# A decode state read moved from TensorE to VectorE, with the state laid out by value channel

## The chip, the cores and the metric

The kernel runs on one core of one Trainium2 chip. The metric is the device time of one execution in microseconds. Three executions of the kernel before took 1695.58, 1692.82 and 1693.93 us, so the median is 1693.93 us.

## The reference, cut to what matters

The program is two layers of a decoder. Each layer has a mixer (a pooling part, four heads of a matrix memory called mLSTM, and a gated MLP over the sequence), then a feed-forward part (dense in layer 0, eight experts with two chosen per token in layer 1), then a gate by per-layer embeddings. One pass serves 512 prompt tokens and 8 samples of one token each. Every sample brings its own matrix memory C, 128 by 128 for each of the four heads. For a sample the chunk has length one, so the memory part comes down to this (one head h, one sample b):

```python
C_new = decay[..., None, None] * C + jnp.einsum('bsh,bshk,bshv->bhkv', w_s, k, v)
n_new = decay[..., None] * n + jnp.einsum('bsh,bshk->bhk', w_s, k)
num = ...   # for one token: q times the new memory, sum over k of q[k] * C_new[k, v]
den = ...   # for one token: q times the new normaliser
h = num / jnp.maximum(jnp.abs(den), jnp.exp(-m_t))[..., None]
```

The new memory C_new is an output too, for every layer, sample and head. The change is about how `num` of the eight samples is computed.

## The kernel before, in words

Activations lie with channels on the 128 partitions and the 520 tokens (512 of the prompt, then 8 samples) along the row; `z[:, c, SEQ:TOK]` are the samples' columns of channel block c.

**The projection loop.** The first part of a layer multiplies the normalised input with `w_in` in 22 slabs, n = 0 to 21, of 128 output channels each. TensorE does 48 matmuls for a slab (`slab`, L802). A slab's weights pass through four staging slots: SyncE loads them (L466), ScalarE rounds a high part (`split`, L1309), VectorE subtracts to get the low part (`split`, L1833). VectorE takes a finished slab out of PSUM into z at L2027, and that eviction frees the PSUM pair for the slab after next. At slab n VectorE and ScalarE first split the weights of slab n + 2, VectorE then evicts slab n, and then each engine runs its share of `mixers(L, n)`, which is written between the slabs. The order on each engine is the order in which this code is written; semaphores tie the engines together.

**The heads.** Head h runs at fixed slabs: at n = 5 + 3h TensorE transposes V and K to token rows and ScalarE makes the decay matrix E; at 6 + 3h TensorE forms the scores S = K Q, and VectorE multiplies them into E (L1926) after GpSimd has masked E and made the weighted keys `kw` (L647, L658), one `kw_ready` for each of four row blocks; at 7 + 3h TensorE multiplies E with V into `nd` (L941), for which it waits on VectorE's `w_ready`, and VectorE normalises; at 8 + 3h the rows go back to channels.

**The samples' memory.** GpSimd loads the states of heads 0 and 1 into the two halves of `Cb` (k on the partitions, then sample, then v) and those of heads 2 and 3 when a half is free (L675). At n = 6 + 3h TensorE transposes the samples' V columns (L930), VectorE copies the 8 rows (L1921), GpSimd stores them to a DRAM scratch (L660) and, once they have landed, loads them back broadcast to all 128 partitions into `Ct`, 512 KB (L664). At n = 8 + 3h VectorE does three operations of 128x1024: `Ct` times the scaled keys, the state times its decay, and their sum (L1955 to L1958). GpSimd stores the new state in `store_state` (L639). TensorE reads the state in `read_state` (L879): eight products for a head, one for each sample, with a 128x128 block of `Cb` as the weights and one column of q as the moving side. It does this for heads 0, 1 and 2 at n = 10, 13 and 16 (L948), behind `nd` and the prompt's state product, and for head 3 at n = 18 (L955). ScalarE copies the results to `numS` (L1479, L1490) and squares them at n = 18 for the norm.

**GpSimd's queue.** GpSimd issues the transfers named above and computes in the same order. After the broadcast of heads 0 and 1 it drains (L667) and computes one `window` of the pooling part (L614 to L626), then stores prompt results, and only then masks E for the next head.

Lines of the profile that stand for many operations: L750 is every matmul, L1828 every VectorE `tensor_tensor`, L1831 every `scalar_tensor_tensor`, L1307 every ScalarE copy. `region_y` holds most mixer buffers, `region_b` holds `Cb` and `Ct`.

Of the kernel before, what the change touches and what calls it, by code (L numbers as in the profile page):

```python
# [30 lines left out]
P = 128  # L31
# [66 lines left out]
def build(nc, A, O):  # L98
    ctx = ExitStack()
    with ctx:  # L100
# [146 lines left out]
        vs, a = view(ry, a, 2, P)  # L247
# [4 lines left out]
        Ct, a = view(rb, a, NB, P)  # L252
        assert a <= 2 * (FCH - DC) * TOK
# [90 lines left out]
        def two(ap):  # L344
# [5 lines left out]
        vrows = nc.dram_tensor("vrows", (DEPTH, H, NB, DH), f32).ap()  # L350
# [19 lines left out]
        gate_l1, gate_lf, gate_scan, gate_g, gate_em = (sem(s) for s in  # L370
                                                        ("gate_l1", "gate_lf", "gate_scan", "gate_g", "gate_em"))
# [10 lines left out]
        vs_ev, vs_st, ct_in, cn_ready, cq_done = (  # L382
            sem(s) for s in ("vs_ev", "vs_st", "ct_in", "cn_ready", "cq_done"))
# [146 lines left out]
        def _(pool):  # L530
# [29 lines left out]
            for L in range(DEPTH):  # L560
# [20 lines left out]
                if L == 0:  # L581
                    for dst, src in small:
# [3 lines left out]
                pool.wait_ge(gate_l1, L + 1)  # L586
# [5 lines left out]
                pool.tensor_tensor(tsm[:, :], rows[:, R_F, SEQ:TOK], m0[:, L, :], ALU.add).then_inc(gate_lf, 1)  # L592
# [6 lines left out]
                                   ALU.subtract).then_inc(gate_g, 1)  # L599
# [33 lines left out]
                pool.wait_ge(gate_g, L + 1)  # L633
# [7 lines left out]
                for h in range(H):  # L641
# [106 lines left out]
        def _(pe):  # L748
# [130 lines left out]
            def read_state(L, h, out):  # L879

                pe.wait_ge(cn_ready, H * L + h + 1)
                for b in range(NB):
                    last = mm(out[:, b:b + 1], Cb[:, h % 2, b], z[:, Z_Q + 3 * h, SEQ + b:SEQ + b + 1])
                last.then_inc(cq_done, 1)

            def mixers(L, n):

                if n == 4:
                    pe.wait_ge(gate_em, L + 1)
# [33 lines left out]
                if h is not None:  # L923
                    hn = H * L + h
                    pe.wait_ge(kv_ev, hn + 1)
                    if hn:
                        pe.wait_ge(hr, hn)
                    for i, o in enumerate((aux[:, 1, :], aux[:, 2, 0:384], aux[:, 0, 0:256], aux[:, 0, 256:384])):
                        if i == 2:
                            nc.tensor.transpose(aux[0:NB, 0, 384:512], z[:, Z_V + 3 * h, SEQ:TOK], ident)  # L930
                        mm(o, z[:, Z_K + 3 * h, i * P:(i + 1) * P], z[:, Z_Q + 3 * h, i * P:SEQ]).then_inc(s_ready, 1)

                h = head_of(n, 7)
                if h is not None:
# [12 lines left out]
                    if h:  # L947
                        read_state(L, h - 1, aux[:, 1, 132:140])  # L948
# [4 lines left out]
                if n == 18:  # L953
                    pe.wait_ge(hr, H * (L + 1))
                    read_state(L, H - 1, aux[:, 0, 0:NB])  # L955
# [349 lines left out]
        def _(act):  # L1305
# [107 lines left out]
            def mixers(L, n):  # L1413

                if n == 0:
# [10 lines left out]
                    nc.scalar.activation(rows[:, R_EM], rows[:, R_EM], ACT.Ln, bias=one[0:H]).then_inc(gate_l1, 1)  # L1426
                if n == 3:
                    act.wait_ge(gate_g, L + 1)
# [7 lines left out]
                    last.then_inc(gate_em, 1)  # L1436
# [27 lines left out]
                if h is not None:  # L1464
# [12 lines left out]
                    if h:  # L1477
                        act.wait_ge(cq_done, H * L + h)
                        cp(numS[:, h - 1, :], aux[:, 1, 132:140])  # L1479
# [8 lines left out]
                if n == 18:  # L1488
                    act.wait_ge(cq_done, H * (L + 1))
                    cp(numS[:, H - 1, :], aux[:, 0, 0:NB])  # L1490
                    act.drain()
# [334 lines left out]
        def _(dve):  # L1826
# [59 lines left out]
            def mixers(L, n):  # L1886
# [5 lines left out]
                if n == 1:  # L1892
                    dve.wait_ge(gate_lf, L + 1)
# [20 lines left out]
                if h is not None:  # L1914
                    hn = H * L + h
                    for i, o in enumerate((aux[:, 1, :], aux[:, 2, 0:384], aux[:, 0, 0:256], aux[:, 0, 256:384])):
                        if i == 2:
                            dve.wait_ge(s_ready, TT * hn + TT)
                            if hn >= 2:
# [537 lines left out]
```

## Time and profile before

| | |
|---|---|
| median of three executions | 1693.93 us (1692.82 to 1695.58) |
| the profiled execution's own time | 1693.99 us |
| its span, first to last instruction | 1692.3 us |
| TensorE busy | 1629.4 us, 96% |
| VectorE busy | 697.8 us, 41% |
| ScalarE busy | 558.5 us, 33% |
| GpSimd busy | 249.9 us, 15% |
| mean granted TensorE clock | 0.978 |

The projection loop with the mixers of layer 0 runs from about 12 to 206 us of the span and that of layer 1 to about 918 us; the experts fill most of what is behind 1019 us. In the timeline a TensorE row gives the time from the first matmul's start to the last one's modelled end, so neighbouring rows overlap by up to 0.25 us; what a group of matmuls costs its engine is read from its start to the start of the next row. An fp32 product shows as two matmul records.

### The profile page before, as it was taken

What the parts mean: (1) busy time and instruction counts of PE and PEld (TensorE: products, weight loads), DVE (VectorE), ACT (ScalarE), POOL (GpSimd) and SP (SyncE); (2) the same over time, 40 slices, a digit from 0 to 9 for tenths busy, and PEclk for the clock granted to TensorE, in tenths of its full rate; (3) what the DMA queues carried; (4) which work ended last, traced back from release to release, by engine and by line L of the source; (5) the groups of instructions that cost most, each with busy time, mean ns of one, the idle gap of its engine ahead of it and who ended that gap; (6) DMA issues with size and microseconds to landing.
All of it is one profiled execution on the core that took longest, in us unless ns stands there. A gap on an engine that the chain in (4) does not pass through costs nothing. (4 is left out here: it accounts for less than half of the span.)

```text
span 1692.3 us, 29795 instructions
## 1 busy us (share of the span) xinstructions
PE 1629.4 (96%) x12582; PEld 1534.0 (91%) x12582; DVE 697.8 (41%) x1071; ACT 558.5 (33%) x950; POOL 249.9 (15%) x323
## 2 busy tenths in 40 slices
PE   7999999999999997989999989999999999999988
PEld 6999998999999996989999869898898989989978
DVE  3564635443244434555555351413314133142355
ACT  5232644222122324343226341413313133131252
POOL 5662301000000002116421030000000000002010
PEclk9999999999999999999999969999999999999999
DMA  5355452232233321413452426787787877879112
GB/s 175 89 85 136 133 179 62 88 94 101 80 89 98 110 77 51 123 58 90 116 108 96 162 100 205 247 272 279 224 298 243 278 277 227 294 237 357 69 52 89
DMA packets 73064, 260.03 MB, mean 154 GB/s; under 512 B 10152, under 2 KB 10672, under 8 KB 72928
## 3 DMA queue, kind: packets, MB, share of 16 engines
q1 hardware_dynamic: 59760, 219.51, 40.1%
q0 software_dynamic: 13184, 38.79, 8.1%
q8 instruction: 91, 1.49, 0.4%
q14 instruction: 29, 0.24, 0.1%
HBM read 237.19 MB, written 21.31 MB: 153 GB/s over the span
## 5 line engine op out<-in xcount | busy, mean ns | idle before, releaser
L750 PE MATMUL lin<-h_hi,whi 128*128 128x260 f32 x1616 | 430.5, 288 | 23.8 <-DVE h_lo L1831 23.6
L750 PE MATMUL lin<-h_lo,whi 128*128 128x260 f32 x1616 | 422.5, 283 | 0.0
L750 PEld LDWEIGHTS lin<-h_hi,whi 128*128 128x128 f32 x1616 | 306.7, 190 | 34.2 <-issue 28.3
L750 PE MATMUL lin<-h_hi,wlo 128*128 128x260 f32 x1616 | 326.4, 284 | 0.0
L750 PEld LDWEIGHTS lin<-h_lo,whi 128*128 128x128 f32 x1616 | 306.3, 190 | 0.3
L750 PE MATMUL lin<-zreg,wreg 128*128 128x160 f32 x2048 | 284.3, 301 | 1.7 <-issue 1.7
L750 PEld LDWEIGHTS lin<-zreg,wreg 128*128 128x128 f32 x2048 | 280.7, 191 | 4.8 <-issue 4.7
L750 PEld LDWEIGHTS lin<-h_hi,wlo 128*128 128x128 f32 x1616 | 249.9, 189 | 0.0
L1828 DVE TENSOR_TENSOR wlo<-wreg,whi 128x1024 fp32r<-128x1024 f32 (+1 forms) x140 | 182.3, 1304 | 86.6 <-ACT whi L1307 86.6
L1307 ACT ACTIVATE whi<-wreg 128x1024 fp32r<-128x1024 f32 (+1 forms) x140 | 151.6, 1089 | 72.2 <-DMA wreg<-in_ffn_w_down 26.7
L1828 DVE TENSOR_TENSOR region_b<-zreg,lin 128x160 f32<-128x160 f32 x88 | 28.3, 321 | 321.0 <-PE lin L750 321.0
L1668 ACT ACTIVATE zreg<-lin 128x160 f32<-128x160 f32 x88 | 26.6, 303 | 313.8 <-PE lin L750 313.8
L1828 DVE TENSOR_TENSOR zreg<-lin,zreg 128x520 f32<-128x520 f32 x79 | 55.1, 697 | 151.3 <-PE lin L750 145.8
L558 POOL TENSOR_TENSOR x<-x,zreg 128x520 f32<-128x520 f32 x16 | 27.0, 1685 | 575.8 <-DVE zreg L1831 575.8
L750 PE MATMUL lin<-zreg,ring_more 128*128 128x160 f32 x768 | 108.9, 302 | 0.0
L750 PEld LDWEIGHTS lin<-zreg,ring_more 128*128 128x128 f32 x768 | 106.9, 192 | 0.0
L750 PE MATMUL aux<-dw,whi 128*128 128x512 f32 x308 | 101.5, 400 | 0.0
L750 PE MATMUL lin<-gu_hi,whi 128*128 128x260 f32 x352 | 92.0, 283 | 0.0
L750 PE MATMUL lin<-gu_lo,whi 128*128 128x260 f32 x352 | 91.9, 282 | 0.0
L1828 DVE TENSOR_TENSOR dw<-wreg,dw 128x1024 fp32r<-128x1024 f32 x56 | 67.9, 1222 | 23.6 <-PE aux L750 21.6
L725 POOL DMA_DIRECT2D yslot<-zreg x7 | 3.9, 561 | 486.8 <-DVE ys L2162 486.8
L1828 DVE TENSOR_TENSOR zreg<-zreg,lin 128x520 f32<-128x520 f32 x30 | 20.9, 697 | 123.6 <-PE lin L750 122.2
(349 smaller groups left out, 2446.3 us busy)
## 6 DMA issues: line engine op xcount, KB each, us to landing
wreg<-in_moe_w_gate SPq DMA_DIRECT2D x64, 512.0 KB, 5.2
wreg<-in_moe_w_up SPq DMA_DIRECT2D x64, 512.0 KB, 5.9
wreg<-in_moe_w_down SPq DMA_DIRECT2D x56, 512.0 KB, 4.5
wreg<-in_w_in_slabs SPq DMA_DIRECT2D x44, 512.0 KB, 4.1
ring_more<-in_moe_w_gate SPq DMA_DIRECT2D x24, 512.0 KB, 4.6
ring_more<-in_moe_w_up SPq DMA_DIRECT2D x24, 512.0 KB, 4.5
wreg<-in_ffn_w_gate SPq DMA_DIRECT2D x22, 512.0 KB, 3.5
wreg<-in_ffn_w_up SPq DMA_DIRECT2D x22, 512.0 KB, 3.5
```

Source lines behind the costliest of these rows:

```text
L558: pool.tensor_tensor(x[:, c], x[:, c], ut[:, 1], ALU.add).then_inc(x_pool, 1)
L725: pool.dma_start(yslot[e * CAP:e * CAP + P, :], ys0).then_inc(y_stored, 16)
L750: return nc.tensor.matmul(out, lhsT, rhs, start=start, stop=stop)
L1307: return nc.scalar.activation(out, in_, ACT.Copy, **k)
L1668: nc.scalar.activation(sg2[:, i % 2], lin[:, (e * 2 * FCH + 2 * i) % 4, 0:CAP], ACT.Silu).then_inc(act_out, 1)
L1828: return nc.vector.tensor_tensor(out, a, b, op)
```

## The change: what it does

The state is laid out with v on the partitions, then sample, then k (the host transposes the input and the output of the kernel, outside the device time). `read_state` is gone from TensorE. In its place VectorE multiplies the new state by q, broadcast to all partitions (128x1024), and sums along k for each sample (128x1024 to 128x8), straight into `numS`: `state_out`, for heads 0, 1 and 2 one slab after the state's update, behind the scores' products of the next head (n = 9, 12, 15), and for head 3 right behind its update (n = 17).

For that k and q, not v, are transposed to rows (two small transposes for a head, not one), copied together, stored together, and broadcast by two transfers of 512 KB into `kq_all`, a single buffer; so GpSimd waits for the `state_out` of the head before (`cq_done`) ahead of the two broadcasts. The update multiplies the broadcast k by the scaled values `vws`, which VectorE makes in one more small operation. TensorE's first `nd` products wait for three score blocks, not two, since the q rows lie in a part of PSUM that `nd` uses. Five gate semaphores become three, with the same waits in the same places.

```diff
-            def read_state(L, h, out):
-
-                pe.wait_ge(cn_ready, H * L + h + 1)
-                for b in range(NB):
-                    last = mm(out[:, b:b + 1], Cb[:, h % 2, b], z[:, Z_Q + 3 * h, SEQ + b:SEQ + b + 1])
-                last.then_inc(cq_done, 1)
...
                     for i, o in enumerate((aux[:, 1, :], aux[:, 2, 0:384], aux[:, 0, 0:256], aux[:, 0, 256:384])):
+                        if i == 1:
+                            nc.tensor.transpose(aux[0:NB, 2, 384:512], z[:, Z_Q + 3 * h, SEQ:TOK], ident)
                         if i == 2:
-                            nc.tensor.transpose(aux[0:NB, 0, 384:512], z[:, Z_V + 3 * h, SEQ:TOK], ident)
+                            nc.tensor.transpose(aux[0:NB, 0, 384:512], z[:, Z_K + 3 * h, SEQ:TOK], ident)
...
-                        pe.wait_ge(w_ready, TT * hn + max(t, 1) + 1)
+                        pe.wait_ge(w_ready, TT * hn + max(t, 2) + 1)
...
-                    pool.wait_ge(vs_ev, hn + 1)
-                    pool.dma_start(vrows[L, h], vs[0:NB, h % 2]).then_inc(vs_st, 16)
+                    pool.wait_ge(kq_ev, hn + 1)
+                    pool.dma_start(kqrows[L, h].rearrange("r b k -> b r k"), kq[0:NB]).then_inc(kq_st, 16)
                     if h:
                         store_state(h - 1)
-                    pool.wait_ge(vs_st, 16 * (hn + 1))
-                    pool.dma_start(Ct[:, :, :].rearrange("p b v -> p (b v)"),
-                                   vrows[L, h].rearrange("b v -> (b v)").partition_broadcast(P)).then_inc(ct_in, 16)
+                    pool.wait_ge(kq_st, 16 * (hn + 1))
+                    if h == 0:
+                        pool.wait_ge(m_out, 32 * (L + 1))
+                    if hn:
+                        pool.wait_ge(cq_done, hn)
+                    for r, landed in enumerate((k_in, q_in)):
+                        pool.dma_start(kq_all[:, r].rearrange("p b k -> p (b k)"),
+                                       kqrows[L, h, r].rearrange("b k -> (b k)").partition_broadcast(P)).then_inc(landed, 16)
                     if h < 2:
                         pool.drain()
                         window(2 + h)
...
-                    if h:
-                        act.wait_ge(cq_done, H * L + h)
-                        cp(numS[:, h - 1, :], aux[:, 1, 132:140])
...
+                    stt(vws[:, h, :], z[:, Z_V + 3 * h, SEQ:TOK], QS, dcs[:, h, 2, :], ALU.mult, ALU.mult)
...
+                def state_out(h):
+
+                    hn = H * L + h
+                    dve.wait_ge(q_in, 16 * (hn + 1))
+                    dve.drain()
+                    tt(Ct[:, :, :], Cb[:, h % 2], kq_all[:, 1], ALU.mult)
+                    dve.drain()
+                    nc.vector.tensor_reduce(numS[:, h, :], Ct[:, :, :], AXX, ALU.add).then_inc(cq_done, 1)
+
+                h = head_of(n, 9)
+                if h is not None and h < H - 1:
+                    state_out(h)
+
                 h = head_of(n, 8)
                 if h is not None:
                     hn = H * L + h
-                    dve.wait_ge(ct_in, 16 * (hn + 1))
+                    dve.wait_ge(k_in, 16 * (hn + 1))
...
-                    tt(Ct[:, :, :], Ct[:, :, :], kws[:, h, :].rearrange("p (b a) -> p b a", a=1).to_broadcast(across), ALU.mult)
+                    tt(Ct[:, :, :], kq_all[:, 0], vws[:, h, :].rearrange("p (b a) -> p b a", a=1).to_broadcast(across), ALU.mult)
                     tt(old, old, dcs[:, h, 1, :].rearrange("p (b a) -> p b a", a=1).to_broadcast(across), ALU.mult)
                     dve.drain()
                     tt(old, old, Ct[:, :, :], ALU.add).then_inc(cn_ready, 1)
+                    if h == H - 1:
+                        state_out(h)
```

On TensorE, at n = 10 of layer 0, from the prompt's state product of head 1 to the first matmuls of slab 11, the rows were:

```order
L750 MATMUL aux<-region_y 128x129 [waits kw_ready]
L750 MATMUL aux<-region_y 128x129 x3
L750 MATMUL aux<-zreg,region_b 128x1 [waits cn_ready]
L750 MATMUL aux<-zreg,region_b 128x1 x7
L750 MATMUL lin<-h_hi,whi 128x260 [waits pair_free1,lo_done]
L750 MATMUL lin<-h_lo,whi 128x260
```

and in the changed kernel, at the same place, with its own line numbers, they are:

```order
L756 MATMUL aux<-region_y 128x129 [waits w_ready]
L756 MATMUL aux<-region_y 128x129 x3
L756 MATMUL aux<-region_y 128x129 [waits kw_ready]
L756 MATMUL aux<-region_y 128x129 x3
L756 MATMUL lin<-h_hi,whi 128x260 [waits pair_free1,lo_done]
L756 MATMUL lin<-h_lo,whi 128x260
```

The eight products with `region_b` (the state) as weights are gone, and slab 11 follows the prompt's state product directly.

On VectorE, at n = 9 of layer 0, from the eviction of slab 9 to that of slab 10, the rows were:

```order
L1828 TENSOR_TENSOR zreg<-lin,zreg 128x520 [waits r_ready,pe_slab]
L1831 SCALAR_TENSOR_TENSOR region_y<-aux,region_y 128x512 [waits s_ready,kw_ready]
L1831 SCALAR_TENSOR_TENSOR region_y<-aux,region_y 128x384 [waits s_ready,kw_ready]
L1921 COPY region_y<-aux 8x128 [waits s_ready]
L1831 SCALAR_TENSOR_TENSOR region_y<-aux,region_y 128x256 [waits kw_ready]
L1831 SCALAR_TENSOR_TENSOR region_y<-aux,region_y 128x128 [waits kw_ready]
L1831 SCALAR_TENSOR_TENSOR region_y<-zreg,region_y 128x8
L1828 TENSOR_TENSOR wlo<-wreg,whi 128x1024 [waits hi_done]
L1828 TENSOR_TENSOR zreg<-lin,zreg 128x520 [waits r_ready,pe_slab]
```

and in the changed kernel they are:

```order
L1821 TENSOR_TENSOR zreg<-lin,zreg 128x520 [waits r_ready,pe_slab]
L1824 SCALAR_TENSOR_TENSOR region_y<-aux,region_y 128x512 [waits s_ready,kw_ready]
L1824 SCALAR_TENSOR_TENSOR region_y<-aux,region_y 128x384 [waits s_ready,kw_ready]
L1914 COPY region_y<-aux 8x256 [waits kq_st,s_ready]
L1824 SCALAR_TENSOR_TENSOR region_y<-aux,region_y 128x256 [waits kw_ready]
L1824 SCALAR_TENSOR_TENSOR region_y<-aux,region_y 128x128 [waits kw_ready]
L1824 SCALAR_TENSOR_TENSOR region_y<-zreg,region_y 128x8 x2
L1821 TENSOR_TENSOR region_b<-region_b,region_y 128x1024 [waits q_in]
L1949 TENSOR_REDUCE region_y<-region_b 128x8
L1821 TENSOR_TENSOR wlo<-wreg,whi 128x1024 [waits hi_done]
L1821 TENSOR_TENSOR zreg<-lin,zreg 128x520 [waits r_ready,pe_slab]
```

The product and the sum of head 0 now stand behind the score products and ahead of the split of slab 12's weights (`wlo`) and the eviction of slab 10.

On GpSimd, behind head 1's last `kw` (n = 9 of layer 0), the rows were:

```order
L660 DMA vrows<-region_y 8x128 [waits vs_ev]
L639 DMA out_new_C_sample<-region_b 128x1024 [waits cn_ready]
L664 DMA region_b<-vrows 128x1024 [waits vs_st]
L614 TENSOR_TENSOR region_c<-region_c 128x2x512
L621 TENSOR_TENSOR region_y<-region_c,const 64x16
```

and in the changed kernel they are:

```order
L661 DMA kqrows<-region_y 8x2x128 [waits kq_ev]
L640 DMA out_new_C_sample<-region_b 128x1024 [waits cn_ready]
L670 DMA region_y<-kqrows 128x1024 [waits cq_done,kq_st]
L670 DMA region_y<-kqrows 128x1024
L615 TENSOR_TENSOR region_c<-region_c 128x2x512
L622 TENSOR_TENSOR region_y<-region_c,const 64x16
```

One more broadcast stands ahead of the pooling window, and the first of the two now also waits for VectorE's `cq_done`.

## Rows read from the trace of the kernel before

**Rows 1.** The page: its span and its busy times, us (share) xinstructions

```profile
span 1692.3 us, 29795 instructions
...
PE 1629.4 (96%) x12582; PEld 1534.0 (91%) x12582; DVE 697.8 (41%) x1071; ACT 558.5 (33%) x950; POOL 249.9 (15%) x323
```

**Rows 2.** TensorE's waits, 55 to 206 us: who <- whom, us, times, longest

```profile
PE lin L750 <- DVE y_lo L1828: 0.3, 1, 0.3
```

**Rows 3.** TensorE's timeline, n = 10 and 18: start, us, line, out<-in, xcount

```profile
106.55 1.84 PE L750 MATMUL aux<-zreg,region_b 128*128 128x1 f32 x16
108.26 0.37 PE L750 MATMUL lin<-h_hi,whi 128*128 128x260 f32 x1
...
174.41 1.84 PE L750 MATMUL aux<-zreg,region_b 128*128 128x1 f32 x16
176.11 2.31 PE L750 MATMUL aux<-region_y,const 128*128 128x512 f32 x8
```

**Rows 4.** TensorE's instructions that read region_b: ns min/median/max, first and last start

```profile
L750 PE MATMUL aux<-zreg,region_b x128: 164/250/251, 106.6 to 888.4; 128*128 128x1 f32 x128
```

**Rows 5.** TensorE's timeline, the small transpose at n = 9

```profile
96.92 0.27 PE L930 MATMUL aux<-const,zreg 128*8 128x128 f32 x1
97.03 0.38 PE L750 MATMUL aux<-zreg 128*128 128x256 f32 x1
```

**Rows 6.** VectorE's timeline, n = 9: in brackets the idle time before and what ended it

```profile
95.62 0.70 DVE L1828 TENSOR_TENSOR zreg<-lin,zreg 128x520 f32<-128x520 f32 x1 [1.48 <-PE lin L750]
...
97.89 0.28 DVE L1921 COPY region_y<-aux 8x128 f32<-8x128 f32 x1
...
98.62 0.15 DVE L1831 SCALAR_TENSOR_TENSOR region_y<-zreg,region_y 128x8 f32<-128x8 f32 x1
98.70 1.21 DVE L1828 TENSOR_TENSOR wlo<-wreg,whi 128x1024 fp32r<-128x1024 f32 x1
103.63 0.70 DVE L1828 TENSOR_TENSOR zreg<-lin,zreg 128x520 f32<-128x520 f32 x1 [3.73 <-PE lin L750]
```

**Rows 7.** VectorE's sums along rows (L1941): ns min/median/max

```profile
L1941 DVE TENSOR_REDUCE region_y<-zreg x8: 677/687/689, 81.5 to 873.0; 128x4 f32<-128x512 f32 x8
```

**Rows 8.** GpSimd's timeline, heads 1 and 2 (n = 9 to 12)

```profile
98.46 0.56 POOL L660 DMA_DIRECT2D vrows<-region_y  x1 [1.23 <-DVE region_y L1921]
...
104.75 0.53 POOL L664 DMA_DIRECT2D region_b<-vrows  x1 [5.17 <-DMA vrows<-region_y]
110.31 3.00 POOL L614 TENSOR_TENSOR region_c<-region_c 128x1024 f32<-128x1024 f32 x1 [5.02 <-issue]
...
123.53 0.60 POOL L658 TENSOR_SCALAR region_y<-region_y 128x128 f32<-128x128 f32 x1
```

**Rows 9.** TensorE's timeline, `nd` and the prompt's state product at n = 13

```profile
130.38 3.29 PE L750 MATMUL aux<-region_y 128*128 128x129 f32 x28
```

**Rows 10.** Two lines' transfers: the issues, and us from issue to landing

```profile
L664 POOL DMA_DIRECT2D region_b<-vrows x8: 532/542/592, 78.6 to 867.9; - x8
...
DMA to landing us min/median/max: 3.7/4.6/5.2
...
L675 POOL DMA_DIRECT2D region_b<-in_state_C_t x4: 546/552/558, 119.0 to 849.6; - x4
...
DMA to landing us min/median/max: 11.2/11.4/12.0
```

**Rows 11.** All transfers by line: count, KB each, median us to landing

```profile
out_new_C_prompt<-region_y POOLq DMA_DIRECT2D x8, 64.0 KB, 2.2
```

**Rows 12.** VectorE's timeline, n = 17 and 18 of layer 0

```profile
169.03 2.35 DVE L1828 TENSOR_TENSOR region_b<-region_b,region_y 128x1024 f32<-128x1024 f32 x2
171.45 1.23 DVE L1828 TENSOR_TENSOR region_b<-region_b 128x1024 f32<-128x1024 f32 x1
...
180.62 1.43 DVE L1831 SCALAR_TENSOR_TENSOR zreg<-zreg,cols,region_y 128x520 f32<-128x520 f32 x2 [5.32 <-ACT region_y L1500]
```

More of the change, by code:

```diff
@@ L246, in build @@
         gsm, a = view(ry, a, 2, NB)
-        vs, a = view(ry, a, 2, P)
+        vws, a = view(ry, a, H, NB)
+        kq, a = view(ry, a, 2, P)
         assert a <= 2 * DC * TOK
@@ L252, in build @@
         Ct, a = view(rb, a, NB, P)
+        kq_all, _ = view(ry, 0, 2, NB, P)
         assert a <= 2 * (FCH - DC) * TOK
@@ L369, in build @@
         sg_ok, gt_ok = sem("sg_ok"), sem("gt_ok")
-        gate_l1, gate_lf, gate_scan, gate_g, gate_em = (sem(s) for s in
-                                                        ("gate_l1", "gate_lf", "gate_scan", "gate_g", "gate_em"))
+        gate_act, gate_pool, gate_scan = (sem(s) for s in ("gate_act", "gate_pool", "gate_scan"))
         lay_in = sem("lay_in")
@@ L381, in build @@
         C_st = sem("C_st")
-        vs_ev, vs_st, ct_in, cn_ready, cq_done = (
-            sem(s) for s in ("vs_ev", "vs_st", "ct_in", "cn_ready", "cq_done"))
+        kq_ev, kq_st, k_in, q_in, cn_ready, cq_done = (
+            sem(s) for s in ("kq_ev", "kq_st", "k_in", "q_in", "cn_ready", "cq_done"))
         kv_t, kv_ev, gb_ready, e_ready, e_mask, s_ready, w_ready = (
@@ L584, in _ @@
                     pool.wait_ge(w_small, 16 * len(small))
-                pool.wait_ge(gate_l1, L + 1)
+                pool.wait_ge(gate_act, 2 * L + 1)
                 pool.tensor_scalar(rows[:, R_F], rows[:, R_F], 0.0, None, ALU.min)
@@ L591, in _ @@
                 pool.memset(rows[:, R_A], 0.0)
-                pool.tensor_tensor(tsm[:, :], rows[:, R_F, SEQ:TOK], m0[:, L, :], ALU.add).then_inc(gate_lf, 1)
+                pool.tensor_tensor(tsm[:, :], rows[:, R_F, SEQ:TOK], m0[:, L, :], ALU.add).then_inc(gate_pool, 1)
                 pool.wait_ge(gate_scan, L + 1)
@@ L954, in mixers @@
                     pe.wait_ge(hr, H * (L + 1))
-                    read_state(L, H - 1, aux[:, 0, 0:NB])
                     pe.wait_ge(g_sq, 2 * L + 2)
@@ L1425, in mixers @@
                     act.drain()
-                    nc.scalar.activation(rows[:, R_EM], rows[:, R_EM], ACT.Ln, bias=one[0:H]).then_inc(gate_l1, 1)
+                    nc.scalar.activation(rows[:, R_EM], rows[:, R_EM], ACT.Ln, bias=one[0:H]).then_inc(gate_act, 1)
                 if n == 3:
-                    act.wait_ge(gate_g, L + 1)
+                    act.wait_ge(gate_pool, 2 * L + 2)
                     nc.scalar.activation(rows[:, R_EM], rows[:, R_M], ACT.Exp, scale=-1.0)
@@ L1435, in mixers @@
                                   rows[:, R_EM:R_A + 1, SEQ:TOK], scale=ident[0:H, h:h + 1])
-                    last.then_inc(gate_em, 1)
+                    last.then_inc(gate_act, 1)
                 if n == 4:
@@ L1918, in mixers @@
                             dve.wait_ge(s_ready, TT * hn + TT)
-                            if hn >= 2:
-                                dve.wait_ge(vs_st, 16 * (hn - 1))
-                            nc.vector.tensor_copy(vs[0:NB, h % 2], aux[0:NB, 0, 384:512]).then_inc(vs_ev, 1)
+                            if hn:
+                                dve.wait_ge(kq_st, 16 * hn)
+                            nc.vector.tensor_copy(kq[0:NB], aux[0:NB, 0:3:2, 384:512]).then_inc(kq_ev, 1)
                         dve.wait_ge(kw_ready, TT * hn + i + 1)
@@ L2423 @@
             "state_n_t": np.asarray(inputs["state_mlstm_n"]).transpose(0, 3, 2, 1),
-            "state_C_t": np.asarray(inputs["state_mlstm_C"]).transpose(0, 2, 3, 1, 4),
+            "state_C_t": np.asarray(inputs["state_mlstm_C"]).transpose(0, 2, 4, 1, 3),
             "gmlp_ws_t": np.asarray(inputs["gmlp_ws"]).transpose(0, 3, 1, 2),
@@ L2450 @@
     out["new_pool_sample"] = np.concatenate([old[:, :, :PST - 1], tail[:, PST:, None]], axis=2)
-    out["new_C_sample"] = out["new_C_sample"].transpose(0, 3, 1, 2, 4)
+    out["new_C_sample"] = out["new_C_sample"].transpose(0, 3, 1, 4, 2)
     out["new_n_sample"] = out["new_n_sample"].transpose(0, 3, 2, 1)
```

14 lines of the change are left out of this document (5 added, 9 removed).

## The prediction

> **What bounds the kernel now.** I read the page first: TensorE is busy for 1629.4 of 1692.3 us, every other engine for at most 41% [rows 1]. Then TensorE's waits in the stretch that the change touches, the projection loop with the mixers of layer 0 from 55 to 206 us. The reader should see one row, 0.3 us in 151 us [rows 2]; layer 1's stretch, 765 to 918 us, gives that same single row. So in this loop TensorE never stands still, every matmul in its queue lengthens the run, and other engines only matter once they make TensorE wait. Then the timelines of TensorE, VectorE and GpSimd around one head, to see what the change takes from the first and how much room the other two have.
>
> **What it removes from TensorE.** Eight groups of eight state products go, 128 records in all [rows 4], since an fp32 product shows as two. The group at n = 10 starts at 106.55 and slab 11 starts at 108.26: 1.71 us. The group at n = 18 starts at 174.41 and the next product at 176.11: 1.70 us [rows 3]. The groups at n = 13 and 16 repeat n = 10, and layer 1 repeats layer 0, so it is 6 x 1.71 + 2 x 1.70 = 13.66 us. From above, the rows' own 1.84 us gives 8 x 1.84 = 14.7 us.
>
> **What it adds to TensorE.** One small transpose for each head and layer. The one that exists starts at 96.92 and the next product at 97.03, so 0.11 us each and 8 x 0.11 = 0.88 us; from above its whole record, 0.27 us, gives 2.2 us [rows 5]. The later `w_ready` (three score blocks, not two) costs nothing: VectorE is through with all four at 98.6 and TensorE comes to `nd` only one slab later, at about 103.4 (slab 10's eviction, at 103.63, marks that slab's end) [rows 6].
>
> **What it adds to VectorE.** A product of 128x1024 like the add in the update, 1.23 us [rows 12]; a sum over 1024 elements a row, which the trace does not show. The sum over 512 takes 0.69 us [rows 7], so it lies between 0.69 (if the length cost nothing) and 1.38 us (in proportion); I take 1.35, near the proportional end, since VectorE's other operations go by length too: 0.70 us for 520 elements [rows 6], 1.23 for 1024 [rows 12]. With the wider copy (0.28 us for 128 elements, so at most 0.28 more), one more operation of 0.15 us [rows 6] and the drains, some 3.0 us a head. At n = 9 VectorE stands idle for 3.73 us in front of slab 10's eviction [rows 6]; n = 12 repeats that. So the work fits and 0.7 us are left. If that cover goes, slab 10's eviction is late, but the eviction frees PSUM for slab 12, and TensorE comes to that a slab later, about 6 us. Queued behind `state_out` on VectorE are that split and that eviction, nothing else. At n = 17 the update of head 3 (2.35 + 1.23 us) is followed by 2.6 us more; VectorE later stands idle for 5.32 us waiting for ScalarE [rows 12]. ScalarE's square then comes some 1 us before the means it goes with, which TensorE now makes 1.7 us sooner. I cost VectorE's part at nothing.
>
> **What it adds to GpSimd and the transfers.** GpSimd waits until the stored rows have landed, issues the broadcast at 104.75, and its drain holds the window until 110.31 [rows 8], which is 5.56 us and just over the longest landing of this transfer, 5.2 us [rows 10]: the drain waits for the landing. With two broadcasts of 512 KB the window starts when the second has landed. A transfer of 64 KB takes 2.2 us [rows 11] and one of 512 KB takes 4.6 us (3.7 to 5.2) [rows 10], so the second should land about 2.4 us behind the first, and the pair 7.0 to 7.6 us after its first issue; the bounds are 5.2 + 0.54 = 5.7 us (side by side) and 2 x 5.2 = 10.4 us (one behind the other, both slow). What hangs on it: the window, then head 2's masked E and `kw`, of which the last ends at 124.13 [rows 8], then VectorE's score products at n = 12, then TensorE's `nd` at n = 13. That starts at 130.38 before [rows 9] and would start at 130.38 - 1.71 + 3 x 0.11 = 129.0. The third block, which `nd` waits for, is ready some 0.5 us before that last `kw` plus 0.4 us of product, so at about 124.0 with the landing at 5.2 us. TensorE therefore waits from a pair of 5.2 + 129.0 - 124.0 = 10.2 us on. At 7.6 us there are 2.6 us to spare. The new `cq_done` wait on the first broadcast is free: `state_out` of head 0 ends at about 98.8 + 2.7 = 101.5, and the stored rows land at 104.6 anyway.
>
> **The sum.** 13.66 - 0.88 = 12.8 us off the profiled execution's 1693.99 us (span 1692.3 us and 1.7 around it) is 1681.2 us. That execution stands 0.06 us from the median of 1693.93, so nothing is shifted. ScalarE loses eight small copies and their waits, which are off the path. Everything behind the loop waits for TensorE and moves with it.
>
> **Rivals.**
>
> *It gives part back through GpSimd's lateness.* If the pair lands at its upper bound and the stored rows land later too, `nd` waits at n = 13. For: at 98.70 VectorE runs a 1.21 us operation right behind the store's issue at 98.46, and GpSimd then waits 5.17 us for 4 KB [rows 6, 8]; in the changed kernel the new product and sum, 2.6 us, run at that very point. If such an operation holds the transfer back, the broadcasts start up to 2.6 us later, the limit for the pair falls from 10.2 to 7.6 us, and a pair of 10.4 us makes TensorE wait 2.8 us in each layer: 1681.2 + 5.6 = 1686.8 us. Against: the slow landing of the store can have other causes, such as what else is in the queue, and even so a pair at 7.0 to 7.6 us passes.
> The Trainium skill, "SBUF — State Buffer", section "SBUF: two separate sides", has a rule that speaks for this rival: while a VectorE operation in a two-port mode holds the port pair that it shares with GpSimd, GpSimd cannot write the descriptors of a transfer it issued, and the transfer waits (for operations with two SBUF inputs, as the product is, the page has the lock only against GpSimd operations that read SBUF). [...]
>
> *Slower: the broadcasts land as late as the state's own load.* That load, also 512 KB through GpSimd's queue in this stage, takes 11.2 to 12.0 us [rows 10]. VectorE waits for k in the middle of its in-order queue, ahead of the next split, eviction and score products; and since `kq_all` is single, a late `state_out` delays the next head's broadcast, so the lateness goes round: VectorE, GpSimd, transfer, VectorE. Followed through layer 0 with a pair of 14 us: `nd` at n = 13 is 3.8 us late, k of head 2 arrives about 12 us after VectorE wants it and `nd` at n = 16 is some 5.5 us late, and `state_out` of head 3 makes the norms at n = 19 some 3 us late. That is 12.3 us a layer, 24.6 in all: 1705.8 us. With 12 us it is about 6.5 us a layer, which eats the 12.8 gained; the mechanism decides from there. Against: the broadcast is contiguous and lands in 3.7 to 5.2 us today [rows 10].
>
> *Nothing moves.* The products could fill time in which TensorE would have waited anyway; then slab 11 would start at 108.26 as before, and the time stays near 1694. Against: slab 11's weights are split by 99.9 (98.70 + 1.21 is already slab 12's) and its PSUM pair was evicted at 96.3 [rows 6], so nothing holds slab 11 back.
>
> **Chances.** All hidden, 1681.2 us: 0.74. Part given back, 1683 to 1690 us: 0.16. Nothing moves: 0.06. Slower: 0.04. The likeliest case alone spans 1693.99 - 14.7 + 0.9 = 1680.2 to 1693.99 - 13.66 + 2.2 = 1682.5 us, and about 1 us of scatter on either side, from the spread of the three executions (1692.82 to 1695.58). The range goes from 1679 to 1687 us, which takes in the first rival's 1686.8. Two kernels can be told apart here from about 0.2%, 3.4 us. Faster by more than that holds the first case and nearly all of the second: 0.89. Within it: 0.07. Slower: 0.04.
>
> **What would show it.** TensorE should go from the prompt's state product straight to the next slab, with no wait in its list for the loop, and the loop of each layer should be 6.4 us shorter. VectorE should show a product of about 1.2 us and a sum of about 1.35 us at n = 9, 12, 15 and 17, with 0.5 to 1 us idle left in front of slab 10's eviction. GpSimd's window should start 7 to 8 us after the first broadcast's issue. I am wrong if TensorE shows waits for `nd` (on VectorE's products), for `lo_done` or for the norms at n = 19, or if VectorE waits for k at n = 11, 14 or 17.

## The result, and the profile after

Four executions of the changed kernel took 1678.52, 1676.88, 1672.08 and 1679.38 us, median 1677.70; four of the kernel before, beside them, 1693.38 us. The ratio is 0.9903 with an interval of 0.9890 to 0.9917, so 15.7 us less (14.1 to 18.6). Forecast were 12.8 us less, 1681.2 us, with a range from 1679 to 1687: the time lies 1.3 us below it.

The page of the changed kernel's profiled execution (1678.52 us), beside [rows 1]:

```profile
span 1676.7 us, 29598 instructions
...
PE 1614.9 (96%) x12462; PEld 1519.3 (91%) x12462; DVE 717.7 (43%) x1095; ACT 557.5 (33%) x942; POOL 252.8 (15%) x331
```

TensorE has 120 records fewer: the 128 of the state products are gone, and 8 of the small transposes are new. VectorE is 20 us busier. TensorE's waits from 55 to 200 us, against [rows 2], are one row as before:

```profile
PE lin L756 <- DVE y_lo L1821: 0.3, 1, 0.3
```

TensorE's timeline at n = 10 and n = 18, against [rows 3]: start, us, line, tiles, count.

```profile
104.19 3.29 PE L756 MATMUL aux<-region_y 128*128 128x129 f32 x28
107.24 0.37 PE L756 MATMUL lin<-h_hi,whi 128*128 128x260 f32 x1
...
170.03 1.02 PE L756 MATMUL aux<-region_y,const 128*128 128x512 f32 x2
```

Slab 11 follows `nd` and the prompt's state product directly, 3.05 us after their start. In before, this row of the same products stands ahead of the reads' row in [rows 3]; slab 11 came 108.26 - 103.43 = 4.83 us after their start:

```profile
103.43 3.29 PE L750 MATMUL aux<-region_y 128*128 128x129 f32 x28
```

To see what the loop itself gained, take one mark at either end that both kernels have: the first transposes of the gates at n = 4 and the first product of the means at n = 18. The first mark is this row, of before and of the changed kernel; the second is 176.11 in [rows 3] and 170.03 above.

```profile
55.66 0.41 PE L891 MATMUL aux<-const,rows 4*128 4x4 f32 x4
```
```profile
56.21 0.41 PE L890 MATMUL aux<-const,rows 4*128 4x4 f32 x4
```

That is 120.45 us before and 113.82 us after, 6.63 us less. Layer 1 gives 120.44 us (768.06 to 888.50) and 113.82 us (762.54 to 876.36). Forecast were 6.4 us a layer. So the loops hold 13.25 of the 15.7 us.

VectorE at n = 9, against [rows 6], with the idle time in brackets:

```profile
98.65 0.41 DVE L1914 COPY region_y<-aux 8x256 f32<-8x256 f32 x1
...
99.82 1.23 DVE L1821 TENSOR_TENSOR region_b<-region_b,region_y 128x1024 f32<-128x1024 f32 x1
101.12 1.22 DVE L1949 TENSOR_REDUCE region_y<-region_b 128x8 f32<-128x1024 f32 x1
...
104.39 0.70 DVE L1821 TENSOR_TENSOR zreg<-lin,zreg 128x520 f32<-128x520 f32 x1 [0.92 <-PE lin L756]
```

The product and the sum fill the gap in front of slab 10's eviction; 0.92 us of 3.73 are left (forecast 0.7). At n = 17 the wait for ScalarE shrinks likewise, from 5.32 us in [rows 12] to 1.81 us:

```profile
174.46 1.43 DVE L1824 SCALAR_TENSOR_TENSOR zreg<-zreg,cols,region_y 128x520 f32<-128x520 f32 x2 [1.81 <-ACT region_y L1493]
```

GpSimd for heads 1 and 2, against [rows 8], and where its lateness arrives, VectorE's score products at n = 12, `nd` at n = 13 (against [rows 9]) and the update at n = 14:

```profile
99.36 0.62 POOL L661 DMA_DIRECT2D kqrows<-region_y  x1 [0.29 <-DVE region_y L1914]
...
107.97 1.06 POOL L670 DMA_DIRECT2D region_y<-kqrows  x2 [7.43 <-DMA kqrows<-region_y]
115.54 3.00 POOL L615 TENSOR_TENSOR region_c<-region_c 128x1024 f32<-128x1024 f32 x1 [6.50 <-issue]
...
128.84 0.60 POOL L659 TENSOR_SCALAR region_y<-region_y 128x128 f32<-128x128 f32 x1
```
```profile
126.86 1.40 DVE L1824 SCALAR_TENSOR_TENSOR region_y<-aux,region_y 128x512 f32<-128x512 f32 x2 [4.62 <-POOL region_y L659]
128.17 0.40 DVE L1914 COPY region_y<-aux 8x256 f32<-8x256 f32 x1
128.53 0.42 DVE L1824 SCALAR_TENSOR_TENSOR region_y<-aux,region_y 128x256 f32<-128x256 f32 x1
```
```profile
129.46 3.29 PE L756 MATMUL aux<-region_y 128*128 128x129 f32 x28
```
```profile
146.06 1.22 DVE L1821 TENSOR_TENSOR region_b<-region_y 128x1024 f32<-128x1024 f32 x1 [6.65 <-DMA region_y<-kqrows]
```

The window starts 7.57 us after the first broadcast's issue. The third score block is ready at 128.53 + 0.42 = 128.95, and `nd` starts at 129.46 without a wait: 0.5 us of cover were left in this execution. At n = 14 VectorE stood idle for 6.65 us until k had landed, and TensorE did not wait for it.

The rest lies behind the loops. From the second mark of layer 1 to the end of the span the profile shows 803.75 us before and 800.36 us after, 3.39 us less; ahead of the first mark and between the loops it shows 1.11 us more. Part of the 3.39 us is TensorE's wait for the rows that the last gather brings, in before and in the changed kernel:

```profile
PE aux L1114 <- DVE zreg L2188: 3.4, 1, 3.4
```
```profile
PE aux L1112 <- DVE zreg L2197: 2.2, 1, 2.2
```

And one stretch of each right behind that wait (columns: stretch, its length, busy time and count of TensorE, its weight loads, VectorE, ScalarE and GpSimd, granted clock, DMA share, GB/s):

```profile
1569.00:1572.40 3.40, 3.40 (x15) 3.40 (x14) 0.00 (x0) 0.00 (x0) 0.00 (x0) 0.50 0.07 23
```
```profile
1555.30:1558.70 3.40, 3.40 (x27) 3.40 (x26) 1.24 (x2) 0.00 (x0) 0.00 (x0) 1.00 0.15 60
```

In before the clock was granted at half, 1.2 GHz, for 3.4 us behind a wait of 3.4 us, and 15 matmul records ran where 27 run in the changed kernel at the full 2.4 GHz. The shorter wait gives 1.2 us, and this stretch an estimated 1.5 us (12 of 27 records in 3.40 us); a half-clock stretch in the router of 34.1 us in place of 37.5 us goes with them. Are they part of the change, or do they differ from execution to execution? That was the open question.

### The profile page after: what moved, and what is told of

Same layout as the page of the kernel before. It is cut to its first block and busy times, and to the rows that moved or that the text cites. A ratio compares the mean times of both kernels' runs of the same rounds, so it can differ in the third digit from the quotient of the medians.

```text
span 1676.7 us, 29598 instructions
## 1 busy us (share of the span) xinstructions
PE 1614.9 (96%) x12462; PEld 1519.3 (91%) x12462; DVE 717.7 (43%) x1095; ACT 557.5 (33%) x942; POOL 252.8 (15%) x331
## 5 line engine op out<-in xcount | busy, mean ns | idle before, releaser
L1821 DVE TENSOR_TENSOR region_b<-zreg,lin 128x160 f32<-128x160 f32 x88 | 28.2, 321 | 319.6 <-PE lin L756 319.6
```

The lines of the kernel that those rows point to most:

```text
L1821: return nc.vector.tensor_tensor(out, a, b, op)
```

## Experiments

Two theories: A, the change is worth what the loops show, and what lies behind them differs with the execution; B, the time behind the loops belongs to the change (the layout, VectorE's or GpSimd's work, or the earlier time itself).

**1. The changed kernel again (no edit).**

> The changed kernel, unedited, timed again beside the kernel before. The gain was 15.7 us where 12.8 were forecast: the two projection loops show 13.5 us of it in the traces, and the rest lies behind them, in a shorter wait for a gather and one half-clock stretch of 3.4 us that is missing near 1569 us. Theory A (the rest belongs to single executions: transfers and clock stretches fall differently each time): over more executions the medians differ by 13.2 to 14 us, the profiled loops again give 13.3 to 13.6 us, and the half-clock stretch behind the gather comes and goes in both kernels. Theory B (the rest belongs to the change): the medians differ by 15 to 16 us again and the stretch is always missing in the changed kernel.

Measured: 1680.0 us (five executions, 1678.24 to 1680.69) against 1693.14 us (seventeen), ratio 0.9924 (0.9911 to 0.9936): 13.1 us, just under what theory A expected and well under theory B's 15 to 16. The loops in the trace are 113.82 and 113.82 us again. The wait for the gather was only this:

```profile
PE aux L1112 <- DVE zreg L2197: 0.2, 1, 0.2
```

The stretch behind it ran at full clock, but another one, which the kernel before and the first trace of the changed kernel do not have, was at half:

```profile
1601.10:1604.50 3.40, 3.40 (x13) 2.92 (x12) 2.36 (x2) 0.60 (x1) 0.00 (x0) 0.50 0.01 2
```

Its stretch in the router is 37.5 us long, as in before, and from the second mark of layer 1 to the end it takes 800.09 us. That fits A: the same program shows another wait and other stretches.

**2. The reads back on TensorE, into columns that nobody reads.**

```diff
+            def read_again(L, h, out):
+                pe.wait_ge(cn_ready, H * L + h + 1)
+                for b in range(NB):
+                    last = mm(out[:, b:b + 1], Cb[:, h % 2, b], z[:, Z_Q + 3 * h, SEQ + b:SEQ + b + 1])
+                last.then_inc(again, 1)
...
+                    if h:
+                        read_again(L, h - 1, aux[:, 1, 132:140])
```

(with head 3's at n = 18; ScalarE's copy and GpSimd's load into the same half of `Cb` wait for `again`, as they waited for the reads before.)

> The changed kernel with the eight groups of eight state products back on TensorE at their old places, into unused PSUM columns that nobody reads, and ScalarE's old wait for them; VectorE and GpSimd keep all their new work. If TensorE's queue alone set the gain, the loops get 8 x 1.71 to 8 x 1.80 = 13.7 to 14.4 us longer again and the whole is 0.9 us above the kernel before (the eight small transposes). Theory A for the rest of the gain: median 0 to 1.5 us above the kernel before. Theory B, if the rest comes from the new layout or from VectorE's and GpSimd's new work: 1 to 2.5 us below the kernel before. If the rest comes only with the shift in time, both fall together and this run does not tell them apart.

Measured: 1693.11 us (eleven) against 1693.14, ratio 1.0003 (0.9994 to 1.0012); the expected 0.9 us more lies inside the interval. The whole gain is gone, with VectorE and GpSimd doing all their new work. The loops are 120.88 us: 7.06 above the changed kernel, so a group costs 7.06 / 4 = 1.765 us, and 0.43 above the kernel before, so a small transpose costs 0.11 us. The trace has no half-clock stretch behind the gather either, and what lies behind the loops takes 799.89 us, so neither comes with the gain. Theory B, as far as it blames the new layout or the new work, asked for 1 to 2.5 us less than before; the interval ends at 1.0 us less.

**3. Before, with one product for each head in place of eight** (the samples all read the state of sample 0).

```diff
-                for b in range(NB):
-                    last = mm(out[:, b:b + 1], Cb[:, h % 2, b], z[:, Z_Q + 3 * h, SEQ + b:SEQ + b + 1])
-                last.then_inc(cq_done, 1)
+                mm(out, Cb[:, h % 2, 0], z[:, Z_Q + 3 * h, SEQ:TOK]).then_inc(cq_done, 1)
```

> The kernel before with one state product for each head in place of eight (the state of sample 0 for all samples): seven of eight products leave TensorE, and nothing is added on VectorE, GpSimd or the queues. A product is two records, so 8 x (1.71 to 1.80) x 7/8 = 12.0 to 12.6 us go. Theory A: median 12 to 13 us below the kernel before. Theory B, if what lies behind the loops gains with the shift in time whatever made it: 14 to 15 us below.

Measured: 1680.67 us, ratio 0.9929 (0.9917 to 0.9942), 12.5 us less; the loops are 114.25 us, 2 x 6.2 = 12.4 us less. With nothing of the change on VectorE, on GpSimd or in the layout, the products taken off TensorE bring their own price and no more: seven eighths of 8 x 1.765 = 14.1 us are 12.4 us. Behind the loops it takes 800.13 us here, so the short time there does not need the new layout or the new work; by experiment 2 it does not need the earlier time either.

**4. Product and sum twice on VectorE.**

```diff
-                    tt(Ct[:, :, :], Cb[:, h % 2], kq_all[:, 1], ALU.mult)
-                    dve.drain()
-                    nc.vector.tensor_reduce(numS[:, h, :], Ct[:, :, :], AXX, ALU.add).then_inc(cq_done, 1)
+                    for _ in range(2):
+                        tt(Ct[:, :, :], Cb[:, h % 2], kq_all[:, 1], ALU.mult)
+                        dve.drain()
+                        last = nc.vector.tensor_reduce(numS[:, h, :], Ct[:, :, :], AXX, ALU.add)
+                        dve.drain()
+                    last.then_inc(cq_done, 1)
```

> The changed kernel with the product and the sum of each head done twice on VectorE (2.45 us more for each head). At n = 9 VectorE was idle for 0.92 us in front of slab 10's eviction, so the eviction comes some 1.6 us late, which TensorE needs only a slab (6 us) later. If VectorE's part is hidden, as forecast: within 1 us of the changed kernel, except at n = 17, where the norms of the samples may come 2.5 us later (0 to 2 us a layer). If VectorE's part is on the path: 2 x 4 x 1.6 = 13 us or more slower than the changed kernel.

Measured: 1679.71 us (1679.10 to 1685.62), ratio 0.9928 (0.9915 to 0.9942), the same as the changed kernel. At n = 9 VectorE now evicts slab 10 with no idle time in front, later than it could:

```profile
102.68 1.22 DVE L1950 TENSOR_REDUCE region_y<-region_b 128x8 f32<-128x1024 f32 x1
103.99 1.22 DVE L1821 TENSOR_TENSOR wlo<-wreg,whi 128x1024 fp32r<-128x1024 f32 x1
105.13 0.69 DVE L1821 TENSOR_TENSOR zreg<-lin,zreg 128x520 f32<-128x520 f32 x1
```

TensorE's waits in the loop are 0.7 us in all and the loops 114.03 and 113.82 us. VectorE's part is hidden with room for as much again.

**5. The pair late.** The broadcasts are sent twice, the second time when the first pair has landed.

```diff
+                    for r in range(2):
+                        pool.dma_start(kq_all[:, r].rearrange("p b k -> p (b k)"),
+                                       kqrows[L, h, r].rearrange("b k -> (b k)").partition_broadcast(P)).then_inc(ahead_in, 16)
+                    pool.wait_ge(ahead_in, 32 * (hn + 1))
                     for r, landed in enumerate((k_in, q_in)):
```

> The changed kernel with the two broadcasts of each head sent twice, the second time (the one that VectorE waits for) only when the first pair has landed. The pair took 7.2 us at heads 0 and 1 of the changed kernel, so k and q should now be there some 14 to 15 us after the first issue, and GpSimd's window starts that much later. This is the price and the case of the forecast's slower rival. By its working with 14 us: TensorE waits 3.8 us for nd at n = 13, 5.5 us at n = 16 and 3 us at n = 19, 12.3 us a layer, so 24.6 us above the changed kernel (1680.0 + 24.6 = 1704.6 us). By the spare of 2.6 us that the forecast gave the pair at n = 13 the wait there would be about 14.5 - 10.2 = 4.3 us; but in the changed kernel's trace the last kw of head 2 ended at 129.44 us and nd started at 129.46 us, so the spare may be gone and the wait there up to 7 us: then 30 us or more in all. If GpSimd's lateness mattered less than the rival says: under 10 us.

Measured: 1708.17 us, ratio 1.0087 (1.0073 to 1.0101) to the kernel before, 28.2 us above experiment 1. GpSimd and TensorE in layer 0:

```profile
113.13 1.06 POOL L670 DMA_DIRECT2D region_y<-kqrows  x2 [7.77 <-DMA kqrows<-region_y]
120.71 1.05 POOL L674 DMA_DIRECT2D region_y<-kqrows  x2 [6.52 <-DMA region_y<-kqrows]
128.61 2.43 POOL L615 TENSOR_TENSOR region_c<-region_c 128x1024 f32<-128x1024 f32 x1 [6.85 <-issue]
```
```profile
140.71 5.95 PE L760 MATMUL aux<-region_y 128*128 128x129 f32 x28 [11.29 <-DVE region_y L1828]
```

The pair is there 15.5 us after the first issue, and `nd` at n = 13 waits 11.29 us; with layer 1 it is the first of these rows. The second is a new wait at n = 19 of layer 0, behind the stretch between the two marks: TensorE waits 2.0 us for ScalarE and the norms:

```profile
PE aux L760 <- DVE region_y L1828: 17.1, 2, 11.3
...
PE aux L760 <- ACT region_y L1497: 2.0, 1, 2.0
```

The loops are 127.96 and 122.24 us, 14.1 and 8.4 us longer. The clock was at half from 132.4 for 13.7 us, during that wait and most of `nd` behind it, which took 5.95 us in place of 3.29. With the wait at n = 19 that makes 24.6 us; the rest of the 28.2 us lies mainly behind layer 1's loop, where this trace takes 805.48 us to the end. So the slower rival was real in kind, and that its size came out (24.6 us for a pair of 14 us) is luck: the loops cost 16.2 and 8.4 us and not 12.3 each, nearly all of the waiting is at n = 13 and none at 16, and half clock adds to it.

**6. Product and sum one slab later**, behind the evictions of slabs 10, 13 and 16.

```diff
-                h = head_of(n, 9)
+                h = head_of(n, 10)
                 if h is not None and h < H - 1:
                     state_out(h)
```

(the call then stands ahead of VectorE's share of `nd`.)

> The changed kernel with state_out of heads 0 to 2 one slab later on VectorE: behind the eviction of slab 10, 13 and 16 in place of ahead of the split. It tests what made the k and q rows' store land late (8.34 us at head 1 and 8.56 us at head 2 of the changed kernel, 6.01 and 7.67 us before). If VectorE's product and sum behind the store hold it back (the rival of the forecast), the stores at heads 1 and 2 land after 5 to 6 us again in both layers. If it is the queue or the larger store, they keep 5 to 8.6 us. The time: within 1 us of the changed kernel, as TensorE does not wait for any of it; up to 3 us more if the later cq_done makes the broadcasts, and with them nd at n = 13, late.

Measured: 1678.89 us, ratio 0.9920 (0.9908 to 0.9932), within the scatter of the changed kernel. The stores are not earlier; head 1's:

```profile
100.40 0.62 POOL L661 DMA_DIRECT2D kqrows<-region_y  x1
109.31 1.07 POOL L670 DMA_DIRECT2D region_y<-kqrows  x2 [7.72 <-DMA kqrows<-region_y]
```

The answer for the store's line, least, median and greatest of eight, here, in the changed kernel and in before:

```profile
DMA to landing us min/median/max: 2.9/3.9/9.0
```
```profile
DMA to landing us min/median/max: 1.8/5.0/8.6
```
```profile
DMA to landing us min/median/max: 1.6/4.4/7.7
```

In this run product and sum come only 5.8 us behind the store's issue, and head 1's store lands as late: 8.4 us after its issue, against 8.3 us in the changed kernel and 6.0 us in before. Experiments 1 and 9 show the other half: with product and sum right behind it, head 1's store landed after 5.0 and 5.5 us. So they do not decide it. What makes the store late was not found.

**7 and 8. TensorE's waits filled, in both kernels.** Products of constants into free PSUM, 0.5 us each, ahead of waits that half-clock stretches follow: the norm behind the output projection, the first chunks of layer 1 and of the embeddings' gate, the router, the last gather and the last norm.

```diff
+            def fill(out, n):
+                for _ in range(n):
+                    mm(out[:, 0:HALF], ident, const[:, 0:HALF])
...
                 mean_of_sum(5 * L + 1)
+                fill(aux[:, 3], 6 if L else 9)
...
+                        if t == TT - 1:
+                            fill(aux[:, 3], 5)
                         pe.wait_ge(cb_b, t + 1)
```

> The kernel before with products of constants that nobody reads (128x260 in fp32, 0.5 us each) put into TensorE's waits that lie ahead of its half-clock stretches: the norms behind the output projections, the first chunks of layer 1 and of the embeddings' gate, the router, the last gather, the last norm; 39 + 22 products in all. If the half-clock stretches come from TensorE standing idle there, the stretches at 254, 674, 732, 985 and 1569 us get shorter or go, and the time falls by 5 to 25 us (half of the busy time at half clock, about 70 us in all, is the upper bound); if products outlast the waits, up to 10 us are lost. For the question of the study: beside the next run it shows what the change is worth when the clock is steadier.

> The changed kernel with the same products in the same waits. Theory A (the rest of the first gain lay in waits and clock stretches that differ from execution to execution): the difference to the filled kernel before is the loops' share, 13.2 to 13.7 us, with less scatter. Theory B (the rest belongs to the change through the clock): the difference falls to 13 us or below only if the stretches go, and is 15 to 16 us if they stay.

Measured: before filled 1686.96 us (1685.32 to 1688.41), ratio 0.9967 (0.9955 to 0.9978), 6.1 us below before, near the lower end of what was expected; changed and filled 1673.38 us (1672.06 to 1673.87), ratio 0.9887 (0.9872 to 0.9901). Between the two lie 13.58 us. Stretches of experiment 1 and then of experiment 8:

```profile
240.00:260.00 20.00, 14.55 (x103) 12.53 (x101) 14.88 (x20) 11.56 (x18) 5.05 (x3) 0.83 0.11 32
650.00:680.00 30.00, 22.83 (x194) 19.13 (x195) 11.58 (x16) 12.16 (x22) 14.21 (x19) 0.89 0.27 82
973.00:1004.00 31.00, 28.32 (x108) 22.84 (x106) 13.04 (x53) 14.58 (x17) 9.66 (x10) 0.50 0.37 138
1590.00:1625.00 35.00, 28.39 (x222) 24.52 (x222) 22.43 (x34) 20.51 (x36) 6.73 (x4) 0.90 0.16 47
```
```profile
240.00:260.00 20.00, 17.60 (x137) 14.86 (x137) 14.88 (x20) 11.68 (x19) 5.08 (x3) 1.00 0.13 41
650.00:680.00 30.00, 27.09 (x227) 22.60 (x227) 12.09 (x17) 14.57 (x24) 13.90 (x19) 1.00 0.28 82
973.00:1004.00 31.00, 29.24 (x99) 24.07 (x100) 10.82 (x29) 12.50 (x15) 10.85 (x12) 0.50 0.43 159
1590.00:1625.00 35.00, 31.16 (x261) 26.31 (x262) 20.24 (x28) 18.54 (x32) 6.74 (x4) 1.00 0.13 43
```

With the waits filled, the granted clock stays full in three of the four stretches; in the router it stays at half, and so it does at the very end of the span. In all, 31.8 and 31.6 us of the span are at half clock in the two filled traces, against 75.5 us in before, 75.3 us in experiment 1 and 60.7 us in experiment 6. With most of what varies gone, the change is worth its loops' share, 13.24 us in these two traces. Changed and filled is the fastest kernel here, 5.5 us below experiment 6 and 19.7 us below the kernel before on the same chip.

**9. The changed kernel a third time (no edit).**

> The changed kernel, unedited, a third time. The first comparison gave 15.7 us (four executions each, interval 13.9 to 18.6 us by its ratio), the second 13.1 us (five against seventeen, 10.8 to 15.1 us); the loops in the traces give 13.3 to 13.5 us, and the pair with TensorE's waits filled 13.6 us. Theory A (what exceeds the loops is the luck of the executions timed): 12.5 to 14.5 us. Theory B (the change is worth 2 us more than its loops): 15 to 16 us.

Measured: 1679.29 us (1677.35 to 1680.91) against 1692.73 us, ratio 0.9914 (0.9901 to 0.9928), 13.4 us. The loops are 113.82 us, the wait for the gather is 2.9 us, and two half-clock stretches of 3.4 us lie behind it, at 1604.8 and 1628.7 us. From the second mark of layer 1 to the end it takes 802.50 us.

The loops of all traces, in us from mark to mark, with each median:

| kernel | layer 0 | layer 1 | median, us |
|---|---|---|---|
| before | 120.45 | 120.44 | 1692.7 to 1693.4 |
| changed, three sets | 113.82 | 113.82 | 1677.7, 1680.0, 1679.3 |
| 2, reads back | 120.88 | 120.88 | 1693.1 |
| 3, before, one product | 114.25 | 114.25 | 1680.7 |
| 4, product and sum twice | 114.03 | 113.82 | 1679.7 |
| 5, pair late | 127.96 | 122.24 | 1708.2 |
| 6, one slab later | 113.83 | 113.82 | 1678.9 |
| 7, before filled | 120.45 | 120.44 | 1687.0 |
| 8, changed and filled | 113.83 | 113.82 | 1673.4 |

## Where the prediction was right, and where it failed

**The mechanism** was right: TensorE's queue sets the loop, the products leave it, and nothing takes their place. Experiments 2 and 3 show it from either side: the products back undo all of the gain, and taking seven of eight out, with nothing else changed, brings 12.5 us.

**The removed groups** were mis-sized: 1.71 and 1.70 us from row to row, 1.765 us by experiment 2, so 14.1 in place of 13.66 us. A row's start-to-start distance left out what the group does to its neighbour: the first state product starts 106.55 - 103.43 = 3.12 us after the products in front of it, while slab 11, put at that place, starts after 3.05 us. The added transposes cost 0.43 us a layer, as forecast (0.88 us in all). The sum is then 13.25, not 12.8 us.

**The failed step** is the last one, "Everything behind the loop waits for TensorE and moves with it", together with the 1 us of scatter on either side. If what lies behind the loops only moved, it would be as long in every trace. It took 803.75 us in before, 800.36, 800.09 and 802.50 us in three traces of the changed kernel, and 799.89 us in experiment 2, which has no gain. The wait for the last gather is 3.4 us in before and 2.2, 0.2 and 2.9 us in the three, and short half-clock stretches come and go behind it.

Of the 3.5 us between the forecast 1681.2 and the measured 1677.70 us, 0.6 us lie in the base (a fourth execution of before moved the median to 1693.38 us, and the forecast was taken off 1693.99), 0.5 us in the mis-sized groups, and 2.4 us outside the loops. The spread of three executions of before (2.8 us) was too small a sample of that: the fourteen executions of the changed kernel run from 1672.08 to 1680.91 us, with a median of 1679.3 us, inside the range. The first set's four include the two lowest. What its 1672.08 us saved has no trace and stays open; its mean granted clock was 0.984, where the other three of the set had 0.978 to 0.980. So 13.25 of the 15.7 us are shown to be the change; the other 2.4 us did not come again in two further sets (13.1 and 13.4 us) nor in the filled pair (13.6 us).

**VectorE** went as forecast: 1.23 and 1.22 us at n = 9 (1.23 and 1.35 were taken), the copy 0.41 us, 0.92 us idle left.

**GpSimd** was late, by an amount that differs with the execution. The window starts 7.57 us after the first issue, as forecast (7 to 8 us), and 8.5 and 6.9 us after it in experiments 1 and 9. The sum held by luck: in the profile the first broadcast lands after 5.9 us, not 4.6, and the second 1.2 us behind it, not 2.4. Head 1's store took 8.3 us, not 6.0, so the 2.6 us to spare at n = 13 shrank to 0.5. In experiments 1 and 9 the third score block is ready at 127.13 and 125.22, and `nd` starts at 129.58 and 129.80: 2.5 and 4.6 us to spare.

The first rival blamed the product and the sum behind the store; experiments 1, 6 and 9 do not bear it out. Nor does the Trainium skill, "SBUF — State Buffer", section "Who interferes with whom": by it a product of two tensors has no two-port mode, a sum along rows never contends with GpSimd, and neither was seen to stall a transfer. So the rule for two-port operations that the prediction cites did not speak for this rival, and the runs agree (5.0 and 5.5 us with both behind the store, 6.0 us in before). That VectorE waited for k at n = 14 was named as a sign of being wrong; it happened (6.65 us, and 0.75 us in experiment 1) and cost nothing: the loops are 113.82 us all the same, since TensorE needs that update's result nowhere any more.

**The slower rival** was given 4 in 100, deciding from about 12 us. In the profiled execution the cover was thinner than that: with 0.5 us to spare at n = 13, a pair of about 8 us would already have made TensorE wait. Its last link did come in experiment 5, 2.0 us at n = 19 where 3 us were forecast.

## What to carry to other kernels

Where an engine's queue has no waits, price a removed group by the distance between the same two instructions with and without it, such as `nd` to the next slab, and not by its own row. When a gain of some 10 us is forecast in a kernel whose executions scatter by 3 us and more, measure the part that the change touches between two marks of the trace: here it repeats to 0.02 us between traces of the same kernel, and it tells at once what belongs to the change and what to the execution.

## What the runs showed of the hardware that was not expected

- An fp32 product with one column costs TensorE 1.765 / 8 = 0.22 us, and one with eight columns the same: in experiment 3 four of these a layer leave 7.06 - 6.20 = 0.86 us, 0.215 us each. Between one column and eight the price did not change.
- VectorE's operations of 128x1024 take 1.22 us alone, but the second of these took 3.26 us where GpSimd's own ran beside it, from 115.54 for 3.00 us, in the changed kernel:

```profile
115.07 1.22 DVE L1821 TENSOR_TENSOR region_b<-region_b,region_y 128x1024 f32<-128x1024 f32 x1
116.36 3.26 DVE L1821 TENSOR_TENSOR region_b<-region_b 128x1024 f32<-128x1024 f32 x1
```

  Both engines lost in turn. GpSimd's operation began while VectorE's first one ran, which kept its 1.22 us, and took 3.00 us where its shortest take 1.89; VectorE's second one then ended 1.1 us after GpSimd's. That agrees with the Trainium skill, "SBUF — State Buffer", section "SBUF: two separate sides", by which the two engines share a port pair that one of them holds for a whole instruction; the page has this for VectorE operations with two SBUF inputs, as these are, against a GpSimd operation that reads SBUF.
- GpSimd's drain behind a broadcast holds it until the transfer has landed: in all eleven traces the window behind it starts 0.3 to 0.5 us after the last broadcast's landing, whether that came 3.8 or 8.1 us after the first of its issues.
- In experiment 1 TensorE was busy for 28.3 of the 31.0 us from 973 us on, in the router, and its clock was still granted at half; with the waits there filled (29.2 us busy) it was too.
